# Two head norms in two parts each, and one expert step fed from idle weight tiles

**Profile.** How to read it: one execution, slowest core, us unless ns; L and a number is a source line. 1 busy time by engine, 2 the same in 40 slices (tenths; PEclk the granted TensorE clock), 3 DMA queues, 4 the chain that set the end, 5 groups by cost and what they waited for, 6 DMA issues and landing times. The chain is left out here.

```text
span 2789.8 us, 37305 instructions
## 1 busy us (share of the span) xinstructions
PE 2667.5 (96%) x14205; PEld 2186.5 (78%) x14209; DVE 1814.7 (65%) x3216; ACT 1078.7 (39%) x1732; POOL 897.8 (32%) x462
## 2 busy tenths in 40 slices
PE   8998998889989999999899999999999999999999
PEld 5776774333477878878788899999999988888887
DVE  7959432111141538429775099998988967889888
ACT  3225734223243322137643233334555533333333
POOL 0011122222224330121120357886322234455542
PEclk9996999999999999999999999999999999999999
DMA  8830048999633345300232147886799799999995
GB/s 349 312 119 1 1 156 325 389 412 368 255 136 121 136 175 186 131 31 1 108 105 93 61 141 249 299 295 219 246 308 322 287 361 391 377 396 391 389 409 218
DMA packets 135472, 646.34 MB, mean 232 GB/s; under 512 B 21536, under 2 KB 22432, under 8 KB 91040
## 3 DMA queue, kind: packets, MB, share of 16 engines
q1 hardware_dynamic: 86224, 485.11, 46.2%
q0 software_dynamic: 48384, 158.38, 15.1%
q10 hardware_dynamic: 720, 0.96, 0.1%
HBM read 620.25 MB, written 75.50 MB: 249 GB/s over the span
## 5 line engine op out<-in xcount | busy, mean ns | idle before, releaser
L195 PE MATMUL psum<-h_hi,w_hi 128*128 128x384 f32 (+1 forms) x1808 | 666.2, 368 | 20.4 <-DVE h_lo L575 4.4
L197 PE MATMUL psum<-h_hi,w_lo 128*128 128x384 f32 (+1 forms) x1808 | 652.5, 361 | 0.0
L196 PE MATMUL psum<-h_lo,w_hi 128*128 128x384 f32 (+1 forms) x1808 | 652.1, 361 | 0.0
L176 POOL TENSOR_TENSOR w_lo<-ring,w_hi 128x2048 fp32r<-128x2048 f32 x39 | 182.7, 4684 | 753.0 <-ACT w_hi L169 569.8
L195 PEld LDWEIGHTS psum<-h_hi,w_hi 128*128 128x128 f32 x1808 | 342.5, 189 | 56.8 <-issue 22.5
L197 PEld LDWEIGHTS psum<-h_hi,w_lo 128*128 128x128 f32 x1808 | 341.8, 189 | 33.9
L196 PEld LDWEIGHTS psum<-h_lo,w_hi 128*128 128x128 f32 x1808 | 342.7, 190 | 32.4 <-issue 1.9
L2700 ACT ACTIVATE w_hi<-ring 128x2048 fp32r<-128x2048 f32 x127 | 242.5, 1910 | 215.0 <-PE psum L197 195.9
L195 PE MATMUL psum<-w_hi,a_hi 128*128 128x512 f32 x768 | 300.4, 391 | 4.7 <-DVE w_lo L2708 3.9
L197 PE MATMUL psum<-w_hi,a_lo 128*128 128x512 f32 x768 | 299.4, 390 | 0.0
L196 PE MATMUL psum<-w_lo,a_hi 128*128 128x512 f32 x768 | 299.3, 390 | 0.0
(11 more groups left out here) (512 smaller groups left out, 4666.6 us busy)
## 6 DMA issues: line engine op xcount, KB each, us to landing
ring<-in_weights SPq DMA_DIRECT2D x199, 1024.0 KB, 7.2
w_expert_in<-in_experts_in SPq DMA_DIRECT2D x32, 2048.0 KB, 11.9
hid_dram<-hid_acts SPq DMA_DIRECT2D x64, 384.0 KB, 5.1
gates_dram<-block_gates SPq DMA_DIRECT2D x24, 1024.0 KB, 12.4
hid_tiles<-hid_dram SPq DMA_DIRECT2D x62, 384.0 KB, 7.6
gate_tiles<-gates_dram SPq DMA_DIRECT2D x15, 1536.0 KB, 13.1
o<-in_ada_later SPq DMA_DIRECT2D x16, 1024.0 KB, 6.6
w_expert_down<-in_experts_down SPq DMA_DIRECT2D x16, 1024.0 KB, 12.0
```

The lines of the kernel that those rows point to most:

```text
L176: eng.tensor_tensor(lo, slot(k, n), hi.bitcast(F32), ALU.subtract).then_inc(k.w_ready, 1)
L195: k.nc.tensor.matmul(out, hi, x_hi, start=start, stop=False)
L196: k.nc.tensor.matmul(out, hi, x_lo, start=False, stop=False)
L197: return k.nc.tensor.matmul(out, lo, x_hi, start=False, stop=stop)
```

**Timings so far.**

| what | before |
|---|---|
| time, median of 3 (lowest to highest) | 2790.2 us (2789.42 to 2796.99) |
| the profiled execution: its time | 2791.78 us |
| the profiled execution: its span | 2789.8 us |
| TensorE (PE) busy | 2667.5 us, 96% |
| VectorE (DVE) busy | 1814.7 us, 65% |
| ScalarE (ACT) busy | 1078.7 us, 39% |
| GpSimd (POOL) busy | 897.8 us, 32% |
| granted TensorE clock, mean | 0.972 |
| moved by DMA | 646.34 MB, 232 GB/s over the span |

**Reference program.**

```python
# first block: two attentions, a norm over each half, a projection, then experts
o = concat([rms_norm(o_a, g_out_a), rms_norm(o_b, g_out_b)], axis=-1)
x = x + gate_m * (o @ w_out)
h = rms_norm(x, g_ffn) * (1.0 + scale_f) + shift_f
hg = einsum('nd,edf->nef', t, w_gate)      # 32 experts, 1024 x 256 each
hu = einsum('nd,edf->nef', t, w_up)
a = silu(hg) * hu * comb[:, :, None]
y = einsum('nef,efd->nd', a, w_down)
# second block: a norm over each head of 128 columns, then a projection
o = diff_attention(q, k_all, v_all, lam)
o = rmsnorm(o, subln_g) * (1.0 - lam_init)
y_attn = o.reshape(B, L, ATTN_OUT) @ w_branch_attn
```

**Patch.**

- The head norm is one object made in the attention stage. An early part (the second half of the columns in the first attention, heads 0 to 6 in the second) is summed, rooted, scaled and turned at the end of the attention stage. The late part (the first half; head 7) is scaled and turned in the projection stage, between the products of chunks: after two of eight chunks in the first stage, after five in the second.
- Eight filler matmuls stand ahead of the first products, and ScalarE splits the next weight tile between the early and the late chunks.
- In the first out-projection stage three of the four tiles of the stage behind the experts are no longer loaded. The four ring tiles take the 4 MB of input weights of expert step 2. The three tiles are loaded in the expert stage, behind the loads that step 19 brings.
- The order of expert steps changes. Both blocks were fixed at steps 0, 3, 6 to 21; now at steps 0, 2, 5 to 20. The extra blocks 0, 1, 2, 3, 4 stood at steps 1, 4, 7, 10, 13; now at 1, 3, 4, 6, 7. From step 3 on the two buffers go on alternating.
- A small constant (`before`) is loaded ahead of the expert weights, no longer behind them.

```diff
-def first_products(k, pe, outs, tile, source, done, ready):
+def first_products(k, pe, outs, tile, source, done, norm, turn_late_at):
...
+    for step, kc in enumerate(norm.order):
+        if step == turn_late_at:
+            norm.turn_late(pe)
+        norm.split(pe, max(step, 1))
...
+    norm = k.norm = HeadNorm(k, k.squares[:], k.head_total, k.vecs[:, G_OUT:G_OUT + KC], range(1, 2), ((3,), (2, 3)))
...
+                norm.turn_early(pe)
...
+                    if t == n:
+                        dve.wait_ge(square_done, 2 * first_sparse)
+                        norm.sum_early(dve)
+                    if t == n + 1:
+                        norm.invert_early(dve)
+                        for i in norm.by_vector(norm.early_by_scalar):
+                            norm.scale_by_vector(i, norm.early)
...
+                    if t == n:
+                        norm.load_root()
+                        norm.root_early(act)
...
+        self.sum_squares(self.late)
+        low(0)
+        low(1)
+        self.invert(dve, self.late, 1)
+        for t in self.by_vector(self.late_by_scalar):
+            self.scale_by_vector(t, self.late)
+        for step in range(2, KC):
+            low(step)
...
-                norm.rows_read(sp)
-                sp.dma_start(before, k.d["before"]).then_inc(consts, 16)
-                stream(k, sp, first, COUNT["out1"])
+                stream(k, sp, first, 1)
+                for j in range(2):
+                    last = first + 2 * (j + 1)
...
+                    sp.wait_ge(k.w_ready, split_number(last) + 1)
+                    sp.dma_start(k.ring_experts[:, j], expert_rows(k.d["experts_in"], expert_of(2, j))).then_inc(k.ring_loaded.sem, 16)
...
-    return s // 3 + (0, DOUBLES, 2 * DOUBLES)[s % 3]
+    if s in (0, 1, STEPS - 1):
+        return (0, DOUBLES, STEPS - 1)[min(s, 2)]
+    late = s - 2
+    return 1 + late // 3 if late % 3 == 0 else DOUBLES + 2 * (late // 3) + late % 3
...
+def in_buffer(s):
...
+    return 2 if s == 2 else s if s < 2 else (s - 1) % 2
...
-                gate_up(2)
                 for s in range(3, n):
                     gate_up(s)
                     down(s - 1)
+                    if s == reload_at:
+                        for tile in range(first_behind + 1, first_behind + SLOTS):
+                            sp.dma_start(slot(k, tile), k.weights[tile]).then_inc(k.tile_loaded[tile % SLOTS], 16)
...
+    norm = k.norm = HeadNorm(k, k.squares2[:], k.squares2[:].rearrange("p t g n -> p t (g n)"), k.vecs[:, SUBLN:SUBLN + 1].broadcast_to([P, KC]),
+                             range(0, DIFF_HEADS - 1), ((3,), ()), 1.0 - LAMBDA_INIT)
...
+                pe.wait_ge(out_copied, n - 1)
+                norm.turn_early(pe)
...
+                    if t == n + 1:
+                        dve.wait_ge(square_done, n - TT)
+                        norm.sum_early(dve)
+                        norm.invert_early(dve)
+                    if t > n:
+                        norm.scale_by_vector(t - n - 1, norm.early)
```

More of the change, by code:

```diff
@@ L410, in chunk_products @@
     mm.then_inc(done, 1)
-def first_products(k, pe, outs, tile, source, done, ready):
+def first_products(k, pe, outs, tile, source, done, norm, turn_late_at):
     wait_split(k, pe, tile)
     hi, lo = parts(k, tile)
-    for kc in range(KC):
-        ready(min(kc + 1, KC - 1))
+    for step, kc in enumerate(norm.order):
+        if step == turn_late_at:
+            norm.turn_late(pe)
+        norm.split(pe, max(step, 1))
         for c, out in enumerate(outs):
             at = (c * KC + kc) * P
-            mm = split_products(k, out, hi[:, at:at + P], lo[:, at:at + P], source[0][:, kc], source[1][:, kc], kc == 0, kc == KC - 1)
-            if kc == KC - 1:
+            mm = split_products(k, out, hi[:, at:at + P], lo[:, at:at + P], source[0][:, kc], source[1][:, kc], step == 0, step == KC - 1)
+            if step == KC - 1:
                 mm.then_inc(done, 1)
@@ L975, in _ @@
                             split(index_pairs + p + 1)
-                    if t > DEEP + 1:
+                    if t == n:
+                        norm.load_root()
+                        norm.root_early(act)
+                    if t == n + 1:
+                        square(t - DEEP - 3)
+                    if t == n + 3:
+                        norm.scale_early_by_scalar(act)
+                    if t > DEEP + 1 and t != n:
                         square(t - DEEP - 2)
@@ L983, with __init__ @@
 class HeadNorm:
-    def __init__(self, k, sb, name, split, groups, gain, squares, by_vector, by_scalar, order, gain_scale=1.0):
-        self.k, self.groups, self.gain, self.squares, self.gain_scale = k, groups, gain, squares, gain_scale
-        self.by_vector, self.by_scalar, self.order, self.parts = by_vector, by_scalar, order, split
+    def __init__(self, k, squares, total, gain, early, by_scalar, gain_scale=1.0):
+        self.k, self.squares, self.total, self.gain, self.gain_scale = k, squares, total, gain, gain_scale
+        self.early_by_scalar, self.late_by_scalar = by_scalar
@@ L989, in __init__ @@
         self.turn, k.head_norms = k.head_norms, k.head_norms + 1
-        self.high_turn, k.activations = k.activations, k.activations + 1
-        self.total, self.rstd = sb(f"{name}_total", [P, TT, groups]), sb(f"{name}_rstd", [P, TT, groups])
-        self.gains, self.idle = sb(f"{name}_gains", [P, KC]), sb(f"{name}_idle", [P, 1])
-    def vector(self, dve):
[L995 to L1044, removed]
@@ L1046, in split @@
-    def split(self, pe, c):
-        pe.wait_ge(self.k.head_norm_sems[4], KC * self.turn + c + 1)
+        self.groups = squares.shape[2]
+        self.width = D // self.groups
+        per_group = KC // self.groups
+        self.early, self.late = early, range(early.stop, self.groups) if early.start == 0 else range(0, early.start)
+        self.order = [g * per_group + c for part in (self.early, self.late) for g in part for c in range(per_group)]
+        self.n_early = len(self.early) * per_group
@@ new lines, in __init__, with part, rows, sum_squares @@
+        self.gains, self.idle = k.head_gains, k.head_idle
+    def part(self, view, groups):
+        return view[:, :, groups.start:groups.stop]
+    def rows(self, t, groups):
+        return self.k.o[:, t, groups.start * self.width:groups.stop * self.width].rearrange("p (g n) -> p g n", g=len(groups))
+    def sum_squares(self, groups):
+        nc, total = self.k.nc, self.part(self.total, groups)
+        if self.squares.shape[-1] > 1:
+            self.k.vstep(nc.vector.tensor_reduce(total, self.part(self.squares, groups), AX.X, ALU.add))
+        nc.vector.tensor_scalar(total, total, 1.0 / self.width, EPS, ALU.mult, ALU.add).then_inc(self.k.head_norm_sems[0], 1)
@@ new lines, in invert, with scale_by_vector @@
+    def invert(self, dve, groups, half):
+        std_ready, rooted = self.k.head_norm_sems[0], self.k.head_norm_sems[5]
+        total = self.part(self.total, groups)
+        dve.wait_ge(rooted, 2 * self.turn + half + 1)
+        self.k.nc.vector.reciprocal(total, total).then_inc(std_ready, 1)
+        dve.wait_ge(std_ready, 4 * self.turn + 2 * half + 2)
+    def scale_by_vector(self, t, groups):
+        rows = self.rows(t, groups)
+        rstd = self.part(self.total, groups)[:, t].unsqueeze(2).broadcast_to([P, len(groups), self.width])
+        self.k.nc.vector.tensor_tensor(rows, rows, rstd, ALU.mult).then_inc(self.k.head_norm_sems[1][self.turn], 1)
@@ new lines, in scale_by_scalar, with by_vector, sum_early @@
+    def scale_by_scalar(self, t, groups):
+        for g in groups:
+            part = self.k.o[:, t, g * self.width:(g + 1) * self.width]
+            ins = self.k.nc.scalar.activation(part, part, ACT.Copy, scale=self.total[:, t, g:g + 1])
+        ins.then_inc(self.k.head_norm_sems[2][self.turn], 1)
+    def by_vector(self, by_scalar):
+        return [t for t in range(TT) if t not in by_scalar]
+    def sum_early(self, dve):
+        self.sum_squares(self.early)
+        self.k.vstep(self.k.nc.vector.tensor_scalar(self.gains, self.gain, self.gain_scale, None, ALU.mult))
@@ new lines, in invert_early, with load_root, root, root_early @@
+    def invert_early(self, dve):
+        self.invert(dve, self.early, 0)
+    def load_root(self):
+        self.k.nc.scalar.activation(self.idle, self.k.eps[:, 0:1], ACT.Sqrt)
+    def root(self, act, groups, half):
+        std_ready, rooted = self.k.head_norm_sems[0], self.k.head_norm_sems[5]
+        total = self.part(self.total, groups)
+        act.wait_ge(std_ready, 4 * self.turn + 2 * half + 1)
+        self.k.nc.scalar.activation(total, total, ACT.Sqrt).then_inc(rooted, 1)
+    def root_early(self, act):
+        self.root(act, self.early, 0)
@@ new lines, in scale_early_by_scalar, with turn_rows @@
+    def scale_early_by_scalar(self, act):
+        act.wait_ge(self.k.head_norm_sems[0], 4 * self.turn + 2)
+        for t in self.early_by_scalar:
```

(127 more changed lines are left out.)

**Predicted.** TensorE was taken to wait for the norm behind each attention (12.0 and 11.2 us) and to starve for weights in the expert stage. Savings of 4 + 3 + 8 = 15 us gave 2775 us, range 2764 to 2788.

**After the run.** The edit hardly moved the run time (-0.22%).

| what | before | after |
|---|---|---|
| median of 20 runs each (lowest to highest) | 2789.78 us (2783.18 to 2796.99) | 2784.84 us (2776.84 to 2789.71) |
| ratio after to before, 95% interval | | 0.9978 (0.9971 to 0.9985) |
| the profiled execution: its time | 2791.78 us | 2784.93 us |
| the profiled execution: its span | 2789.8 us | 2783.0 us |
| granted TensorE clock, mean | 0.972 | 0.975 |

The kernel is 0.22% faster, about 5 us. First the norms: the timeline of the changed kernel behind the first attention (start, length, instruction, idle before), which answers to the earlier trace rows.

What follows compares the result with a forecast made beforehand.

Steps and rivals of the forecast that it cites:

- 8 us saved in the expert stage: Expert stage: about 12 us of TensorE starving for weights, clock included, to go and 4 to return at the reload.
- The forecast of 4 us: Step 19 of the expert stage: displaced tiles, 3 MB or 7 us, return where loads keep up; 4 us of starving return.
- Early starving: Expert stage: 4 MB leave a stretch at about 421 GB/s, 10 us of transfers; about 12 us of starving go.
- The crowded gathers: Expert steps 1 to 7 instead of 1 to 13: used gathers crowd there, so early steps need nearly full transfers each.
- the way to slower: Expert stage: crowded gathers and reload starve TensorE 18 us more, norms give back 7 us; about 2808 us; slower 0.06.
- The norms, 7 us expected: Gaps between attention and projection products: 4 us saved behind the first attention and 3 us behind the second.
- 8 of the 12 us of gap were to stay: First norm: early turns 2.9 us, late ones as much, some 2.5 for barrier and first two splits; 4 us saved.
- The early turns: Half of the first norm's turns, moved ahead of the barrier: estimated at 2.9 us.
- 3 forecast: Second norm: seven of eight heads turned early, behind a last VectorE scaling, barrier and loads later; 3 us saved.

**Why the prediction was wrong.**

**Main cause.** The change gained 5 us and not 15 mainly because its expert part, put at 8 us, gained nothing. That part took the 4 MB of one expert step's input weights out of a stretch where the DMA engines were full; they were loaded ahead of the stage, into the ring of four weight tiles, which otherwise keeps tiles for a later stage there. The three ring tiles (3 MB) that had to give way were loaded at step 19 of 24 (the reload). Each step starts with a group of 32 products with its input weights, and without waits the groups stand 11.69 us apart. Over that pace 31.4 us were lost up to step 16 before the change and 24.8 after it, so 6.6 us were saved; at steps 20 and 21 nothing was lost before and 7.9 us after. That the reload is the cause of these 7.9 was shown by moving it alone: with the three tiles loaded behind the last step's weights, nothing was lost at steps 20 and 21, and the whole change took 2777.27 us, against 2783.75 us as made, on the same chip: about as little as with the norms alone. A second pair with the extra blocks in another order gave 5.4 us for the same move. With the expert part alone the kernel took 2790.91 us against 2790.72 before; with the two-part norms alone 2778.82.

**The step that failed: 8 us saved in the expert stage,** 12 us of starving gone and 4 us back, since loads were said to keep up at step 19. By the traces 6.6 went and 7.9 came back. The loads did keep up at that place, but with nothing to spare. The kernel before, 60 us from step 18 on, in a window (busy of PE, PEld, DVE, ACT, POOL, then PEclk, DMA share, GB/s):

```profile
683.00:743.00 60.00, 60.00 (x300) 22.71 (x298) 9.84 (x17) 18.20 (x50) 14.64 (x15) 1.00 0.88 353
```

TensorE is busy without a gap. The DMA engines are 0.88 busy, and idle mostly in the last few microseconds: the four windows of 15 us from 675 to 735 us have shares of 1.01, 0.94, 1.01 and 1.00, the one behind them 0.33. Three tiles more, 3.1 MB at the stage's best rate of some 424 GB/s, are an estimated 7.4 us. In the changed kernel TensorE waited 5.48 us for step 20's weights, and its next group took 9.23 us instead of 7.04: 7.7 us together. The forecast of 4 us took the absence of waiting for room. The tiles were also issued ahead of step 20's weights; whether they would have cost less right behind them was not tested.

The Trainium skill's page "DMA: Bandwidth & Descriptors", section "Where 436 GB/s comes from", puts the ceiling of the ports between a core's DMA engines and its on-chip memory at 435 GB/s; the trace agrees, the changed kernel's fullest window of 15 us (495 to 510) reached 429 GB/s at a share of 1.02. The same section says that for transfers between HBM and this memory a limit of about 358 GB/s per core binds; the weights come from HBM, one core ran, and 429 GB/s is above that, so here the measurement decides.

The stage as a whole has little room too. What moved in it, in the kernel before and then in the changed one (windows 443 to 755 and 438 to 752 us):

```profile
DMA packets 19256, 113.97 MB, mean 365 GB/s; under 512 B 8717, under 2 KB 8717, under 8 KB 10592
```

```profile
DMA packets 19435, 113.55 MB, mean 362 GB/s; under 512 B 8720, under 2 KB 8720, under 8 KB 10608
```

The reload put back most of what the ring had taken out: 0.4 MB less in 114. At 424 GB/s these 114 MB are an estimated 269 us of a stretch of 312, so a load that moves from one place in it to another finds little idle time.

**Early starving, 12 us expected to go: 6.6 went.** Waits of the kernel before, then of the changed one, from their timelines ("issue" means that the profile names no releaser; that these are waits for weights is read from the DMA engines beside them, 1.00 busy from 525 to 540 us and 0.81 from 615 to 630 before, 1.01 from 510 to 540 and 0.85 from 555 to 570 after):

```profile
536.12 9.66 PE L1515 MATMUL psum<-w_expert_in,x_turn 128*64 128x512 f32 x32 [5.42 <-issue]
...
622.29 9.24 PE L1515 MATMUL psum<-w_expert_in,x_turn 128*64 128x512 f32 x32 [7.18 <-issue]
```

```profile
516.94 9.03 PE L1643 MATMUL psum<-w_expert_in,x_turn 128*64 128x512 f32 x32 [7.53 <-issue]
...
533.28 8.78 PE L1643 MATMUL psum<-w_expert_in,x_turn 128*64 128x512 f32 x32 [2.49 <-issue]
...
564.82 8.78 PE L1643 MATMUL psum<-w_expert_in,x_turn 128*64 128x512 f32 x32 [4.01 <-issue]
```

The waits end at step 9 now and at step 13 before, but there are about as many. Why 4 MB, some 10 us of transfers, bring 6.6 us in this order of steps, 2.3 with the used extra blocks back at their old steps (31.4 to 29.1) and 10.2 beside the old norms (31.4 to 21.2) wasn't settled. The ring and the new order of steps were not timed apart.

**The crowded gathers, named with the reload as the way to slower:** not shown as a loss. Putting the used extra blocks, whose weights are gathered by a row index, back at steps 1, 4, 7, 10, 13 raised the early loss from 24.8 to 29.1 us, and the time, 2783.63 us, didn't differ from the change's beyond its interval. The reload, the other half of that way, did cost time.

**The norms, 7 us expected: about 12.** Alone they took the kernel from 2790.72 to 2778.82 us. The mechanism was right and its sizes were too small. Behind the first attention 8 of the 12 us of gap were to stay, turns included, and 4 to go. The early turns took 1.92 us and not 2.9; 4.4 us of gap stay, and 1.9 us of late turns between the products, so 5.7 us went there. From the last attention group to the first expert product 8.1 us went. The other 2.4 us fit the clock, whose grant was 1.00 in the windows 345 to 360 and 375 to 390 where it had been 0.77 and 0.92, but no run separates this. Behind the second attention the first product came 5.1 us sooner after the attention and 1.6 us came back behind it: 3.5 us, with 3 forecast. This figure is rough: from that first product to the end it took 1405.1 and 1402.2 us in the two profiles with the old norms, and 1406.2 to 1408.5 in the six with the new ones.

That the time still fell inside the stated 2764 to 2788 us is luck in part: the expert stage was put 8 us too high and the norms 5 us too low.

**What stays open.** Norms of 12 us and an expert part of 0, each timed alone, would make 12 together, and the whole change gave 5 to 6 in two sets of runs. The two profiles differ by 6.8 us, made up of 8.1 and 3.5 us saved at the norms, 1.3 lost in the expert stage, and 3.5 us by which the changed kernel reached the last products of the first attention later. Most of such a difference one kernel shows by itself: the changed kernel started these products at 348.18 us in one profile and at 345.42 in another, and all the kernels between 343.19 and 348.38, the latest with the old norms and the new expert part. Whether a few microseconds of it belong to the change on the mean was not tested. Nor does the time show the early saving beside the new norms: with the reload at the end the whole change took 0.9954 of the time before (0.9936 to 0.9972) and the norms alone 0.9949 (0.9933 to 0.9964), though from the first to the last group it was 291.3 us with the one and 297.6 with the other.

**What to carry to other kernels.**

Before a load is moved, look for idle DMA time where it will land and not only where it leaves: a stretch in which the computing engine never waits may still have full transfers. Here 3.1 MB put into such a stretch stopped TensorE for 5.48 us, and the slow products behind the stop took 2.2 us more. When a buffer is borrowed, what it held must come back; here the place that cost nothing was behind the last loads of the stage. A chain of small steps at a stage's border (sum, root, scale, turn, split) can be worth cutting in two where part of its data is complete early: two such cuts took about 12 of 2790 us here, and of the later part 1.9 us of turns stayed between the products.

**What the runs showed of the hardware.**

- A short starving costs more than its wait. Behind waits of 3.8 to 7.5 us the next group of 32 products took 8.8 to 10.0 us instead of 7.04, and the granted clock of windows of 15 us with such a wait was 0.77 to 0.89. At step 20 of the changed kernel TensorE stood idle for 5.48 us; then the clock was at 0.50, the 1.2 GHz level, from 700.85 to 705.20 us, and at 1.00, the 2.4 GHz level, from there to 709.50, close to the group's end. Without the wait, with the reload at the end of the stage, the window 690 to 705 with the same step ran at 1.00. The Trainium skill's page "TensorE: Matmul & The Clock Gate", section "HAM oscillation — how this bites in real kernels", tells of products that start at the low clock behind waits for a DMA; this trace agrees: behind 5.48 us of wait at step 20 the group took 2.2 us more.
- The same code does not take the same time in every execution. The last products of the first attention, ahead of nearly all that the change touches, started at points up to 5 us apart in eight profiles. In the stretch 40 to 50 us the granted clock was 0.85 in the kernel before and 0.68 in the changed one, with the DMA engines full in both (1.01).
